# Sample head factors computed in groups, and other steps around them moved, in a two-layer decoder step

## The diff under test

Query chunks keep their per-block sums for the prompt's two blocks only (three in layer A). The squares of the 8 sample tokens go to a buffer of their own (one more ScalarE instruction per chunk), and the sample factors are made per group: A (2 chunks), M (2), W (6). For a group two small matmuls sum the squares and add the epsilon term (QS), GpSimd raises to the power -0.5, VectorE widens (QX), one transpose turns (QN), one multiplication scales all of the group's sample columns. The two 512-column widenings of the keys go from VectorE to ScalarE. In the list, M0 and M1 go behind every second slab, the input splits of layer B (XB) stand first in their lines, and the sample gate's split (GB s) stands ahead of the last unit's values.

```diff
-QB = [at - BLK for at in KVB[1:]]
+QB = [0, BLK]
...
-P m00 | RB rx | HS aq0 | EV au0 | EV am0
-P m01 | HS aq1 | HX aq0
-P m02 | HN aq0 | HX aq1 | GT am0 | SM mem
-P m03 | HN aq1 | MS 0
-P am1 | MF 0
+P m00 | HS aq0 | RB rx | EV au0 | EV am0
+P m01 | HS aq1
+P m02 | QS A | GT am0 | SM mem
+P m03 | QX A | MS 0
+P am1 | QN A | MF 0
...
-P bk1 | XS 0 | HS bk0 | HX bk0 | XB 1
-P bv0 | RB r0 | HN bk0 | HS bk1 | HX bk1 | XB 2
-P bv1 | HN bk1 | TV bv0 | XB 3
+P bk1 | XB 1 | XS 0 | HS bk0 | HX bk0
+P bv0 | RB r0 | XB 2 | HN bk0 | HS bk1 | HX bk1
+P bv1 | XB 3 | HN bk1 | TV bv0
 P bqm0 | TV bv1
-P bqm1 | HS bqm0 | HX bqm0
-P bq0 | HS bqm1 | HN bqm0 | HX bqm1
-P bq1 | HS bq0 | HN bqm1 | BQ Ms | SC M0 | HX bq0
-P bq2 | IV M0 | HS bq1 | HN bq0 | SC M1 | HX bq1
-P bq3 | IV M1 | HS bq2 | HN bq1 | SC Ms | TR M0 | HX bq2
-P bm0 | IV Ms | HS bq3 | HN bq2 | SC W00 | TR M1 | HX bq3
-P bm1 | IV W00 | GT bm0 | HN bq3
-P bq4 | GT bm1 | PV M0 | TR Ms | SC W10
-P bq5 | HS bq4 | IV W10 | PV M1 | TR W00 | SC W01 | HX bq4
-P bg0 | HS bq5 | IV W01 | HN bq4 | PV Ms | TR W10 | SC W11 | HX bq5
-P bg1 | GT bg0 | IV W11 | HN bq5 | GB 3 | BQ Ws
-P bg2 | GT bg1 | PV W00 | TR W01 | SC W02
+P bqm1 | HS bqm0
+P bq0 | HS bqm1 | QS M | SC M0
+P bq1 | IV M0 | HS bq0 | QX M
+P bq2 | QN M | BQ Ms | HS bq1 | SC M1 | TR M0
+P bq3 | IV M1 | HS bq2
+P bm0 | HS bq3 | SC Ms | TR M1
+P bm1 | IV Ms | SC W00 | GT bm0
+P bq4 | IV W00 | GT bm1 | PV M0 | TR Ms | SC W10
+P bq5 | HS bq4 | IV W10 | PV M1 | TR W00 | SC W01
+P bg0 | HS bq5 | IV W01 | PV Ms | TR W10 | SC W11 | QS W
+P bg1 | GT bg0 | IV W11 | GB 3 | QX W
+P bg2 | QN W | BQ Ws | GT bg1 | PV W00 | TR W01 | SC W02
...
-P bg5 | ... | PV Ws | PA bo2 | PV W12 | GB s | GB 2
+P bg5 | ... | PV Ws | PA bo2 | GB s | PV W12 | GB 2
...
             def head_rows(name):
...
-                for j, at in enumerate([0] if name in QUERIES else head_blocks(name)[0]):
+                for j, at in enumerate(head_blocks(name)[0]):
                     last = tr(ps_h[:, at:at + P], head_w[:, j * P:(j + 1) * P], ident)
...
+            def sample_sums(g):
+                rows, at, i = group_rows(g)
+                pe.wait_ge(sample_squares, (at + rows) // DS)
+                H.wait_free(pe, "sums " + g)
+                pe.wait_ge(sample_sums_in, 1 if g == "A" else 2)
+                mm(ps_h[0:rows, 0:2], sample_sq[:, at:at + rows], head_sel, start=True, stop=False, skip_group_check=True)
+                mm(ps_h[0:rows, 0:2], sample_x[:, 0 if g == "A" else 1, 0:rows], eps_col[:, :], start=False, stop=True,
+                   skip_group_check=True).then_inc(H.full[0], 1)
+
+            def sample_rows(g):
+                rows = group_rows(g)[0]
+                pe.wait_ge(head_widened, WIDE.index(g) + 1)
+                H.wait_free(pe, g)
+                tr(ps_h[:, 0:rows], head_w[0:rows, 0:P], ident[0:rows, 0:rows]).then_inc(H.full[0], 1)
...
-                f(head_sq[:, i, 0:n], ps_z[:, b, 0:n], ACT.Square).then_inc(head_squares, 1)
+                full = n - DS if name in QUERIES else n
+                f(head_sq[:, i, 0:full], ps_z[:, b, 0:full], ACT.Square).then_inc(head_squares, 1)
+                if name in QUERIES:
+                    at = SAMPLE_AT[name]
+                    f(sample_sq[:, at:at + DS], ps_z[:, b, full:n], ACT.Square).then_inc(sample_squares, 1)
...
+            def head_wide(name):        # on ScalarE, keys only
+                i, nb = HEAD[name] % 2, len(head_blocks(name)[0])
+                act.wait_ge(head_rstd, NORM[name] + 1)
+                if WIDE.index(name) >= 1:
+                    H.wait_full(act, WIDE[WIDE.index(name) - 1])
+                factors = head_r[:, i, 0:2 * nb]
+                f(head_w[:, 0:nb * P].rearrange("p (h d) -> p h d", d=HD),
+                  factors.rearrange("p (h d) -> p h d", d=1).to_broadcast([P, 2 * nb, HD]), ACT.Copy).then_inc(head_widened, 1)
...
+            def sample_wide(g):         # on VectorE
+                rows, at, i = group_rows(g)
+                dve.wait_ge(sample_rstd, i + 1)
+                if WIDE.index(g) >= 1:
+                    H.wait_full(dve, WIDE[WIDE.index(g) - 1])
+                ve.tensor_copy(head_w[0:rows, 0:P].rearrange("p (h d) -> p h d", d=HD),
+                               sample_r[0:rows, i, :].rearrange("p (h d) -> p h d", d=1).to_broadcast([rows, 2, HD])).then_inc(head_widened, 1)
...
+                ve.tensor_tensor(q, ps_h[:, 0:rows].rearrange("p (c t) -> p c t", t=DS), q, ALU.mult).then_inc(H.free[0], 1)
...
                 ve.tensor_tensor(sum_x[:, :], first[:, 0:NX], first[:, NX:2 * NX], ALU.add).then_inc(sums_in, 1)
+                dve.wait_ge(sums_in, 1)
+                ve.tensor_copy(sample_x[:, 0].rearrange("p (c t) -> p c t", t=DS),
+                               sum_x[:, NX - DS:NX].rearrange("p (c t) -> p c t", c=1).to_broadcast([P, POOLC, DS])).then_inc(sample_sums_in, 1)
```

More of the change, by code:

```diff
@@ L138 @@
 P bk0 | XB 0
-P bk1 | XS 0 | HS bk0 | HX bk0 | XB 1
-P bv0 | RB r0 | HN bk0 | HS bk1 | HX bk1 | XB 2
-P bv1 | HN bk1 | TV bv0 | XB 3
+P bk1 | XB 1 | XS 0 | HS bk0 | HX bk0
+P bv0 | RB r0 | XB 2 | HN bk0 | HS bk1 | HX bk1
+P bv1 | XB 3 | HN bk1 | TV bv0
 P bqm0 | TV bv1
-P bqm1 | HS bqm0 | HX bqm0
-P bq0 | HS bqm1 | HN bqm0 | HX bqm1
-P bq1 | HS bq0 | HN bqm1 | BQ Ms | SC M0 | HX bq0
-P bq2 | IV M0 | HS bq1 | HN bq0 | SC M1 | HX bq1
-P bq3 | IV M1 | HS bq2 | HN bq1 | SC Ms | TR M0 | HX bq2
-P bm0 | IV Ms | HS bq3 | HN bq2 | SC W00 | TR M1 | HX bq3
-P bm1 | IV W00 | GT bm0 | HN bq3
-P bq4 | GT bm1 | PV M0 | TR Ms | SC W10
-P bq5 | HS bq4 | IV W10 | PV M1 | TR W00 | SC W01 | HX bq4
-P bg0 | HS bq5 | IV W01 | HN bq4 | PV Ms | TR W10 | SC W11 | HX bq5
-P bg1 | GT bg0 | IV W11 | HN bq5 | GB 3 | BQ Ws
-P bg2 | GT bg1 | PV W00 | TR W01 | SC W02
+P bqm1 | HS bqm0
[10 more added lines that the diff above has]
+P bg2 | QN W | BQ Ws | GT bg1 | PV W00 | TR W01 | SC W02
 P bg3 | IV W02 | GT bg2 | PV W10 | TR W11 | SC W12
 P bg4 | IV W12 | GT bg3 | PV W01 | TR W02 | SC Ws | GB 0
-P bg5 | IV Ws | GT bg4 | PV W11 | TR W12 | GT bg5 | PA bo0 | PV W02 | GB 1 | TR Ws | PA bo1 | PV Ws | PA bo2 | PV W12 | GB s | GB 2
+P bg5 | IV Ws | GT bg4 | PV W11 | TR W12 | GT bg5 | PA bo0 | PV W02 | GB 1 | TR Ws | PA bo1 | PV Ws | PA bo2 | GB s | PV W12 | GB 2
 P bo0 | P bo1 | P bo2 | P bo3 | P bo4 | P bo5 | P bo6 | P bo7
@@ L178 @@
 QUERIES = AQ + BQ + BQM
+WIDE = steps("HN", "QN")
+GROUPS = {"A": AQ, "M": BQM, "W": BQ}
+SAMPLE_AT = {name: DS * i for i, name in enumerate(AQ + BQM + BQ)}
 GATES = [n for n in SLABS if n in AGM + AG + BGM + BG]
@@ L276, in build @@
         e2_q = sb("e2_q", [2, 5])
-        rq_a, rq_b = sb("rq_a", [2, len(KVB), 2]), sb("rq_b", [KC, len(QB), 2])
+        rq_a, rq_b = sb("rq_a", [2, 1 + NBLK, 2]), sb("rq_b", [KC, NBLK, 2])
+        sample_sq, sample_r, sample_x = sb("sample_sq", [len(QUERIES) * DS]), sb("sample_r", [3, 2]), sb("sample_x", [2, POOLC * DS])
+        eps_col = sb("eps_col", [2])
         ones = sb("ones", [P])
@@ L327, in build @@
         V = Ring(sems("v_full", 1), sems("v_free", 1), [n for k, n in STEPS if k in ("SX", "PV", "XS", "RB")])
-        H = Ring(sems("h_full", 1), sems("h_free", 1), steps("HN"))
+        H = Ring(sems("h_full", 1), sems("h_free", 1), [n if k != "QS" else "sums " + n for k, n in STEPS if k in ("HN", "QN", "QS")])
         raw_in = sems("raw_in", RAW_SLOTS)
@@ L345, in build @@
         token_rstd, head_widened = sem("token_rstd"), sem("head_widened")
+        sample_squares, sample_sums_in, sample_rstd = sem("sample_squares"), sem("sample_sums_in"), sem("sample_rstd")
         tanh_in, gate_in = sem("tanh_in"), sem("gate_in")
@@ L368, in head_blocks, with group_rows @@
             if name in AQ:
-                return KVB, e2_q[:, 0, 1:5]
-            return (KVB, e2_t[:, 2, 0:4]) if name in BK else (QB, e2_q[:, 1, 1:4])
+                return KVB[0:1 + NBLK], e2_q[:, 0, 1:2 + NBLK]
+            return (KVB, e2_t[:, 2, 0:4]) if name in BK else (QB, e2_q[:, 1, 1:1 + NBLK])
+        def group_rows(g):
+            return DS * len(GROUPS[g]), SAMPLE_AT[GROUPS[g][0]], list(GROUPS).index(g)
         def query_factors(name):
@@ L409, in head_free @@
                 before = HEADS[HEAD[name] - HEAD_SLOTS]
-                if before in VALUES:
+                if before in ROPED:
+                    eng.wait_ge(head_turned, ROPED.index(before) + 1)
+                else:
                     T.wait_full(eng, before)
-                else:
-                    H.wait_read(eng, before)
             return HEAD[name] % HEAD_SLOTS
@@ L578, in project @@
                     if ring is Z2:
-                        H.wait_read(pe, NORMED[-1])
+                        H.wait_read(pe, "W")
                     if name in PAIR:
@@ L622, in head_rows @@
             def head_rows(name):
-                pe.wait_ge(head_widened, NORM[name] + 1)
+                pe.wait_ge(head_widened, WIDE.index(name) + 1)
                 H.wait_free(pe, name)
```

(56 more changed lines are left out.)

## The program it belongs to

```python
def rms_norm(x, g):
    y = x * lax.rsqrt(jnp.mean(x * x, axis=-1, keepdims=True) + EPS)
    return y * g

def memory_branch(qm, gm, q_gain, mk, mv):
    q = rms_norm(qm.reshape(B, T, MEM_HEADS, HEAD_DIM), q_gain)
    s = jnp.einsum('bthd,bmhd->bhtm', q, mk) * HEAD_DIM ** -0.5
    p = jax.nn.softmax(s, axis=-1)
    return jnp.einsum('bhtm,bmhd->bthd', p, mv).reshape(B, T, MEM_W) * jax.nn.silu(gm)

# layer B
z = rms_norm(x, norm_b) @ w_in_b
q, gq, qm, gm = jnp.split(z, ...)
q = rope_partial(rms_norm(q.reshape(B, T, N_Q_HEADS, HEAD_DIM), q_norm), pos)
o = swa_banded(q, k, v, sinks)          # prompt; swa_window(...) for the sample stream
x = x + jnp.concatenate([o * silu(gq), memory_branch(qm, gm, ...)], -1) @ w_out_b
```

## The kernel as it stood

| | us |
|---|---|
| median of 3 runs | 300.87 (300.72 to 302.04) |
| the profiled execution | 301.3, its span 299.5 |
| TensorE matmuls busy | 289.5 (97%) |
| TensorE weight loads busy (overlap them) | 264.5 (88%) |
| VectorE / ScalarE / GpSimd busy | 193.5 / 151.1 / 96.5 |

### Profiler output for the unedited kernel

How to read it: one execution, slowest core, us unless ns; L and a number is a source line. 1 busy time by engine, 2 the same in 40 slices (tenths; PEclk the granted TensorE clock), 3 DMA queues, 4 the chain that set the end, 5 groups by cost and what they waited for, 6 DMA issues and landing times.

```text
span 299.5 us, 5233 instructions; the slowest of 8 cores (296.5 to 299.5 us)
## 1 busy us (share of the span) xinstructions
PE 289.5 (97%) x1978; PEld 264.5 (88%) x1978; DVE 193.5 (65%) x379; ACT 151.1 (50%) x314; POOL 96.5 (32%) x101
## 2 busy tenths in 40 slices
PE   8789999999999999999999999999999999999996
PEld 8679789989888998769999999897899888898996
DVE  0667755767869557574645559757586688885651
ACT  2589273366643354244345543647736557663420
POOL 0000253729894020000222155035961663331000
PEclk9999999999999999999999999999999999999999
DMA  5999995193222642314334422444224214232391
GB/s 94 316 246 297 268 297 228 43 346 120 70 72 70 210 142 70 91 53 139 94 121 140 139 73 70 142 140 142 70 73 141 72 71 142 70 138 78 103 281 55
DMA packets 14825, 41.41 MB, mean 138 GB/s; under 512 B 2984, under 2 KB 4784, under 8 KB 14672
## 3 DMA queue, kind: packets, MB, share of 16 engines
q1 hardware_dynamic: 14800, 41.07, 43.4%
HBM read 38.57 MB, written 2.75 MB: 138 GB/s over the span
## 4 chain that ended last, share of the span: by engine, by line
PE 76%; DVE 9%; DMA 4%; POOL 3%; ACT 3%; issue 2%; SPq 2%; DVEq 0%; ACTq 0%; POOLq 0%
PE ps_z L591 51%; PE ps_s L556 7%; DMA raw_sb<-w 4%; PE ps_v L738 3%; PE ps_s L685 3%; PE ps_t L705 2%; PE ps_t L618 1%; PE ps_t L701 1%; DVE split_b_sb L1073 1%; POOL head_r_sb L1435 1%; DVE slabs_sb L1063 1%; PE ps_t L744 1%; PE ps_h L591 1%; DVE split_b_sb L1079 1%; DVE slabs_sb L1068 1%
## 5 line engine op out<-in xcount | busy, mean ns | idle before, releaser
L591 PE MATMUL ps_z<-split_a_sb,slabs_sb 128*128 128x392 f32 (+2 forms) x648 | 112.6, 330 | 3.7 <-DVE split_a_sb L1073 1.6
L591 PEld LDWEIGHTS ps_z<-split_a_sb,slabs_sb 128*128 128x128 f32 x648 | 106.1, 188 | 8.1 <-issue 3.7
L591 PE MATMUL ps_z<-split_b_sb,slabs_sb 128*128 128x264 f32 (+1 forms) x576 | 85.3, 306 | 0.7 <-DVE split_b_sb L1073 0.7
L591 PEld LDWEIGHTS ps_z<-split_b_sb,slabs_sb 128*128 128x128 f32 x576 | 81.8, 188 | 3.5 <-issue 2.3
L1063 DVE TENSOR_TENSOR slabs_sb<-raw_sb,slabs_sb 128x1024 fp32r<-128x1024 f32 x50 | 61.8, 1237 | 24.2 <-ACT slabs_sb L831 24.0
L831 ACT ACTIVATE slabs_sb<-raw_sb 128x1024 fp32r<-128x1024 f32 x50 | 52.7, 1053 | 16.7 <-PE ps_z L591 10.2
L1465 POOL TENSOR_TENSOR attn_sb<-attn_sb,inv_sb 128x512 f32<-128x512 f32 (+3 forms) x14 | 18.7, 1333 | 24.4 <-DVE inv_sb L1243 24.3
L556 PE MATMUL ps_s<-slabs_sb,split_b_sb 128*128 128x512 f32 x96 | 23.6, 397 | 0.0
L893 ACT ACTIVATE turned_sb<-gate_sb 128x392 f32<-128x392 f32 (+1 forms) x16 | 7.6, 478 | 26.9 <-DVE gate_sb L1138 26.9
L839 ACT ACTIVATE split_a_sb<-x_sb,tables_sb 128x408 fp32r<-128x408 f32 (+1 forms) x16 | 9.6, 626 | 22.3 <-DVE x_sb L1293 19.0
L556 PEld LDWEIGHTS ps_s<-slabs_sb,split_b_sb 128*128 128x128 f32 x96 | 17.5, 188 | 3.5
(11 more groups left out here) (185 smaller groups left out, 367.3 us busy)
## 6 DMA issues: line engine op xcount, KB each, us to landing
raw_sb<-w SPq DMA_DIRECT2D x58, 512.0 KB, 3.5
x_sb<-x SPq DMA_DIRECT2D x4, 408.0 KB, 9.8
y<-x_sb SPq DMA_DIRECT2D x8, 132.0 KB
raw_sb<-w SPq DMA_DIRECT2D x4, 256.0 KB, 8.8
gate_sb<-memx SPq DMA_DIRECT2D x4, 256.0 KB, 14.2
attn_sb<-mem_rows SPq DMA_DIRECT2D x1, 1024.0 KB, 6.0
mixw_sb<-mix SPq DMA_DIRECT2D x1, 896.0 KB, 6.9
km_s_sb<-mem_ks SPq DMA_DIRECT2D x1, 512.0 KB, 9.4
```

The source lines that it names most:

```text
L591: last = mm(bank[:, 0:n], slabs[:, s % SPLIT_SLOTS, ws, kc, :], src[:, xs, kc, col:col + n], start=(i == 0 and ws + xs == 0), stop=(i == K ...
```

## Timing with the edit

Slower: a run takes 0.54% more time than it did.

| | before | after |
|---|---|---|
| median | 301.05 us (21 runs) | 302.54 us (21 runs, lowest 301.0) |
| ratio, with 95% interval | | 1.0054 [1.0038, 1.007] |
| profiled execution, its span (slowest core) | 301.3, 299.5 (core 2) | 302.72, 300.9 (core 7) |
| spans of the eight cores | 296.5 to 299.5 | 297.0 to 300.9 |

The change makes the kernel slower by about half a per cent. (The ratio leaves single disturbed runs, up to 337 us before and 322.8 us after, out.) First the lines that answer to the earlier trace rows: the page's first part, and TensorE's groups by shape, with busy us, mean ns | idle us before them and what ended it.

The account below looks back on a forecast made before the run. The prediction took TensorE to bound the kernel: 2.0 us less work, 1.7 us less waiting and 0.6 us more at the start made -3.1 us. It forecast 297.8 us, range 296.0 to 300.4.

Parts of the forecast that it names:

- 2.0 us less TensorE work: Head sums and factor transposes dropped, small group steps added: net about 2.6 us less busy time, counted as 2.0 for overlap.
- TensorE bounds this kernel: Whole kernel: TensorE's matmuls are busy for 289.5 of 299.5 us, so its work and the waits before it count.
- Together about 1.7 us: TensorE's waits: four named ones go or shrink, together about 1.7 us less.
- the input split's 0.7: Layer B's first slab: its 0.7 us wait for the input split was expected to go.
- the exponentials' 0.5: Score unit: its 0.5 us wait for the exponentials before it goes, with two slabs between M0 and M1.
- the last split's 0.6: Last output slabs: their 0.6 us wait falls to about 0.2, the sample split no longer behind the last unit.
- The 0.4 behind VectorE's rotation: A weight transpose's 0.4 us wait behind VectorE's rotation mostly goes, with VectorE's shorter queue.
- 0.6 us more: Kernel's start: extra small ScalarE squares and a copy after the token sums add an estimated 0.6 us.
- The way to the other side that was named: Around the keys: ScalarE waits in order, TensorE waits a few microseconds; about 303.5 us; chance of slower overall 0.09.

## Afterwards

### Why the prediction was wrong

The prediction expected 297.8 us, by 2.0 us less TensorE work, 1.7 us less waiting and 0.6 us lost at the start. Measured were 302.54 us.

The main cause of the slowdown is one wait that the change puts on TensorE: 1.72 us, on every core, before the transposition of the window chunks' sample factors, since VectorE widens them only behind the memory gate's split. It costs its own time and, on some cores, a granted clock of 0.50 behind it. With the widening put ahead of the split and nothing else changed, the kernel took 0.9943 of the time before instead of 1.0054; with the wait kept but filled with useless products, 1.0007; with such a wait put into the kernel before (it came out at 2.35 us), 1.0125.

- "TensorE bounds this kernel" held, and the work did fall, but the term was too large. Between layer A's token sums and the last matmul, at a full clock, TensorE was busy for 261.62 us instead of 262.91: 1.3 us less, not 2.0. Without the three new waits told below it was 261.12 us, 1.8 less, so 0.5 of the shortfall of 0.7 went with the waits. Beyond that, the removed records overlapped their neighbours more than was allowed for. In the chain of the kernel before, a slab's 24 products take 2.89 us behind a lone transposition, which hides their beginning; behind head sums, 3.02 us:

```profile
194.44 0.56 PE ps_t L618 x6
195.00 3.02 PE ps_z L591 x24
198.02 0.56 PE ps_t L618 x6
198.59 0.17 PE ps_h L627
198.75 2.89 PE ps_z L591 x24
```

  After the change these slabs start behind head sums (0.34 us in place of 0.56) and take 3.01 us, so part of the 0.17 us came back. 
- "Together about 1.7 us" of waits removed (the parts named come nearer to 1.9): the input split's 0.7 and the exponentials' 0.5 did go, and the last split's 0.6 fell to 0.3. The 0.4 behind VectorE's rotation did not fall: transpositions of weights stood behind it for 0.4 and 0.3 us before, 0.5 and 0.2 after. This is the step that failed: it went through the waits of before and asked which would end, and priced the added group steps as TensorE work alone. It did not ask when their inputs, and those of the steps moved, come. Three new waits stand where old work was moved: 1.72 us for the window group's factors, widened behind the memory gate's split; 0.74 us before a slab's head sums, since ScalarE copies the first memory unit's weights out only behind the exponentials of the second (on core 2 these end at 209.2 us and the copy at 210.2); 0.64 us for the keys' factors, since the split that no longer waits now stands ahead of their variance. In sum TensorE stood still for 1.27 us more, not 1.7 less. With all three orders mended (the widening ahead of the memory gate's split, the input split behind the keys' variance, ScalarE's copy ahead of the exponentials) the same stretch took 3.45 us less than before, 1.8 by less work and 1.7 by less standing still, and the kernel 297.5 us beside 301.11. So the change is worth about what was forecast once none of these waits is there; that the waits come to 1.7 us again is in part luck, as 0.3 of it is a wait in layer A that the prediction did not name, and the rotation's did not fall.
- "0.6 us more" at the start, for ScalarE's extra squares, was not seen, and is not ruled out. The extra square takes 0.07 us of the chain there, and layer A's token sums begin at a median of 28.7 us over the eight cores, 28.9 before; but in the profiles of the other kernels run the median is 28.6 to 29.6 us with the changed start and 29.3 with the old one, a spread larger than the term. On one core of eight the wait there was 2.2 us and the clock fell behind it; whether the change has a part in that wait was not tried.
- The way to the other side that was named, ScalarE waiting in order for the key factors, gives about the measured time (303.5), by luck, as the place is wrong. With the keys' widening back on VectorE the wait there was 0.8 us instead of 0.6. The order that cost most was VectorE's, at the window factors; ScalarE's cost the 0.74 us at the memory unit's weights.
- The clock was in no term. A sum of waits prices each at its length; here the same 1.72 us was free of further cost on most cores and cost some 3 us more on core 1 (18.28 and 14.87 us for two stretches, against 17.82 and 12.33). As the time is that of the slowest of eight cores, nearly every run pays for it: in 19 of 20 runs the slowest core was one with a lowered mean clock.

### What to carry to other kernels

When steps are regrouped on an engine that works in order, list for each step that stays on the bottleneck when its input will be ready: the producer's place in its own engine's queue, and what that queue waits for. A tiny operation (here 0.21 us) put behind one that waits for another engine inherits the whole wait, and one swap in the list can be worth more than the work that was saved. On eight cores, price a new wait of TensorE of some 1.7 us by more than its length, and look at the granted clock of every core, not of the slowest alone.

### What the runs showed of the hardware

A single wait of 1.72 us, after 6.08 us of unbroken products at a full clock, was enough for TensorE's granted clock to fall to 0.50 behind it: on two cores of eight in the changed kernel's profile, and on four of eight in that of the changed kernel with the keys' widening back on VectorE. Behind the wait of 2.35 us it fell on five of eight. On these eleven cores the fall came 0.1 to 1.5 us after work had resumed and lasted 3 to 7 us. On core 1 of the changed kernel eight products of a score unit took 1.23 us then instead of 0.71, and 24 products of 264 columns, in whose course the clock came back, 4.48 us instead of 3.18. Filling most of the wait with products of ones (0.38 us left) kept the clock at 1.00 on all eight. The length of a wait alone does not tell: two cores fell behind waits of 1.04 and 1.20 us in layer A of the kernel with the wait of 2.35 us, while of three cores that waited 1.8 us at the start, in three kernels, one fell. That cores with the same program and the same wait fare differently agrees with the Trainium skill, "TensorE: Matmul & The Clock Gate", section "What's actually happening", by which the gate's watch runs free of the kernel's start; the runs here show the spread over cores, and not its cause.
